# adaLN product in four 32-column tiles of TensorE, moved between early w_in chunks, with w_in quarters inside the attention loop and rotary angles made first

**Profiler page.** How to read it: one execution, slowest core, us unless ns; L and a number is a source line. 1 busy time by engine, 2 the same in 40 slices (tenths; PEclk the granted TensorE clock), 3 DMA queues, 4 the chain that set the end, 5 groups by cost and what they waited for, 6 DMA issues and landing times.

```text
span 1677.7 us, 23818 instructions
## 1 busy us (share of the span) xinstructions
PE 1606.8 (96%) x8289; PEld 1257.9 (75%) x8290; DVE 1390.3 (83%) x1660; ACT 1066.5 (64%) x1120; POOL 27.3 (2%) x20
## 2 busy tenths in 40 slices
PE   7599998979999999999999999999999999999996
PEld 3387744547888888888888888888888888888885
DVE  3754635366999999999999999999999999999997
ACT  1245523224777777777777777777777777777773
POOL 0500000000000000000000000000000000000000
PEclk9799998988999999999999999999999999999999
DMA  8654465443988998888888888999889888888892
GB/s 318 198 201 160 154 213 200 150 153 105 324 319 307 322 322 303 304 322 322 319 323 322 322 321 320 322 315 322 316 309 323 320 300 309 323 321 321 321 322 109
DMA packets 232625, 468.76 MB, mean 279 GB/s; under 512 B 5837, under 2 KB 6426, under 8 KB 232378
## 3 DMA queue, kind: packets, MB, share of 16 engines
q1 hardware_dynamic: 232266, 467.28, 78.1%
q10 hardware_dynamic: 336, 1.18, 0.2%
HBM read 467.40 MB, written 1.05 MB: 279 GB/s over the span
## 4 chain that ended last, share of the span: by engine, by line
PE 92%; DVE 5%; ACT 1%; DMA 1%; issue 1%; SPq 0%; DVEq 0%; ACTq 0%
PE ps L762 21%; PE ps L764 21%; PE ps L763 21%; PE ps L741 5%; PE ps L540 5%; PE pss L783 4%; PE pss L540 2%; PE ps L773 2%; PE pss L556 2%; PE ps L750 2%; PE pss L558 2%; PE pss L557 2%; PE ps L556 1%; DMA ring<-in_w_ada_dram 1%; PE ps L558 1%; PE ps L557 1%
## 5 line engine op out<-in xcount | busy, mean ns | idle before, releaser
L974 ACT ACTIVATE w_hi<-ring 128x2048 fp32r<-128x2048 f32 x384 | 735.9, 1917 | 241.1 <-PE ps L764 213.4
L1325 DVE TENSOR_TENSOR w_lo<-ring,w_hi 128x2048 fp32r<-128x2048 f32 x384 | 868.5, 2282 | 3.7 <-PE ps L764 3.7
L762 PE MATMUL ps<-w_hi,xe_hi 128*128 128x512 f32 x1024 | 423.8, 414 | 0.0
L763 PE MATMUL ps<-w_lo,xe_hi 128*128 128x512 f32 x1024 | 399.1, 390 | 0.0
L764 PE MATMUL ps<-w_hi,xe_lo 128*128 128x512 f32 x1024 | 399.0, 390 | 0.0
L764 PEld LDWEIGHTS ps<-w_hi,xe_lo 128*128 128x128 f32 x1024 | 192.2, 188 | 41.0
L763 PEld LDWEIGHTS ps<-w_lo,xe_hi 128*128 128x128 f32 x1024 | 192.7, 188 | 39.0
L762 PEld LDWEIGHTS ps<-w_hi,xe_hi 128*128 128x128 f32 x1024 | 193.4, 189 | 36.4
L762 PE MATMUL ps<-w_hi,aT_hi 128*128 128x512 f32 x512 | 208.2, 407 | 0.0
L764 PE MATMUL ps<-w_hi,aT_lo 128*128 128x512 f32 x512 | 200.3, 391 | 0.0
L763 PE MATMUL ps<-w_lo,aT_hi 128*128 128x512 f32 x512 | 199.1, 389 | 0.0
(11 more groups left out here) (229 smaller groups left out, 1673.4 us busy)
## 6 DMA issues: line engine op xcount, KB each, us to landing
ring<-in_w_exp_dram SPq DMA_DIRECT2D x192, 2048.0 KB, 8.0
ring<-in_w_ada_dram SPq DMA_DIRECT2D x12, 2048.0 KB, 7.9
ring<-in_w_in_dram SPq DMA_DIRECT2D x11, 2048.0 KB, 7.9
ring<-in_w_proj_a_dram SPq DMA_DIRECT2D x2, 2048.0 KB, 7.6
ring<-in_w_out_dram SPq DMA_DIRECT2D x2, 2048.0 KB, 7.6
ring<-in_w_proj_b_dram SPq DMA_DIRECT2D x1, 2048.0 KB, 7.7
x<-in_x_dram SPq DMA_DIRECT2D x2, 512.0 KB, 10.1
gt<-in_b_ada_dram SPq DMA_DIRECT2D x2, 512.0 KB, 10.9
```

The lines of the kernel that those rows point to most:

```text
L762: nc.tensor.matmul(dst, hi[:, k, :], w_h, start=(k == 0 and j >= W1_CHUNKS), stop=False)
L763: nc.tensor.matmul(dst, hi[:, k, :], w_l, start=False, stop=False)
L974: nc.scalar.activation(w_hi[:, unit % HI_RING, :], raw_chunk(j)[:, half * HALF_CHUNK:(half + 1) * HALF_CHUNK], ACT.Copy).then_inc(hi_ready, 1)
L1325: nc.vector.tensor_tensor(w_lo[:, unit % LO_RING, :], raw_chunk(j)[:, half * HALF_CHUNK:(half + 1) * HALF_CHUNK], w_hi[:, unit % HI_RING, ...
```

**Old kernel.**

| what | value |
|---|---|
| times of three runs | 1679.13, 1679.68, 1675.89 us, median 1679.13 us |
| profiled execution, its span | 1677.7 us |
| busy in the span | PE 96%, DVE 83%, ACT 64%, POOL 2% |
| 0 to 47 us | first four w_ada products, modulation, h |
| 47 to 145 us | w_in chunks 0 to 6 |
| 156 to 273 us | attention with fills |
| from 398 us on | experts (item loop) |

**Task.**

```python
mod = silu(c) @ w_ada + b_ada                 # c: (1, 1024), w_ada: (1024, 6144)
sh1, sc1, gt1, sh2, sc2, gt2 = split(mod, 6)
h = rmsnorm(x, g_pre_mix) * (1 + sc1) + sh1
z = h @ w_in                                  # w_in: (1024, 5632): q, k, v, u, gate_a, gate_b
q, k = partial_rope(q, positions), partial_rope(k, positions)
o = rmsnorm(diff_attention(q, k, v, lam), g_subln) * 0.8       # 8 heads, two softmaxes each
y_a = o @ w_proj_a
y_b = multiscale_pool(u, w_pool) @ w_proj_b
x = x + gt1 * rmsnorm((sigmoid(gate_a) * y_a + sigmoid(gate_b) * y_b) @ w_out, g_post_mix)
h = rmsnorm(x, g_pre_ffn) * (1 + sc2) + sh2
x = x + gt2 * rmsnorm(moe(h), g_post_ffn)     # top 4 of 32 experts
```

**Patch.**

- The w_ada product uses four tiles of 128 rows x 32 columns of TensorE: contraction blocks 2t and 2t+1 go to tile t, and the four tiles write their partial sums to four groups of 32 partitions of one bank. `silu_rep` repeats each value 32 times instead of 128.
- ScalarE copies that bank to SBUF (`mrow`). A matmul with a constant that is 1 in one row per tile adds the four partial sums: four matmuls with one output column each give columns (`to_columns`), one of 512 columns gives rows repeated over 128 partitions (gates gt1, gt2).
- The eight later w_ada chunks move from the attention loop to between the first seven w_in chunks, in the loads as well. Each attention unit now takes one quarter of a w_in chunk.
- The rotary angles are made right after the first norm of x, and their sine after the second row copy.
- The first quarters are rounded and split between the blocks of h instead of ahead of them.

```diff
-C_COLS = C_FREQ + HALF
+C_ROWS = C_FREQ + HALF
+C_COLS = C_ROWS + P
+TILES = 4
...
+    c[::P // TILES, C_ROWS:C_ROWS + P] = 1.0
...
-CHUNKS = ([("ada", b) for b in ADA_COLS] + [("in", b) for b in range(N_IN)]
-          + [("ada", b) for b in ADA_GATE1 + ADA_COLS2 + ADA_GATE2]
+ADA_LATER = ADA_COLS2 + ADA_GATE1 + ADA_GATE2
+Z_EARLY = 7
+EARLY = [c for b in range(Z_EARLY) for c in (("in", b), ("ada", ADA_LATER[b]))]
+CHUNKS = ([("ada", b) for b in ADA_COLS] + EARLY + [("ada", b) for b in ADA_LATER[Z_EARLY:]]
+          + [("in", b) for b in range(Z_EARLY, N_IN)]
...
-FILLS = ([(("in", b), half) for b in range(Z_EARLY, N_IN) for half in range(2)]
-         + [(("ada", b), None) for b in ADA_GATE1 + ADA_COLS2 + ADA_GATE2])
-FILL_LAST = {c: f for f, (c, _) in enumerate(FILLS)}
-FILL_ACT = NT * (N_IN - Z_EARLY)
...
-            def modulation(n, dst):
-                return product(dst, lambda k: silu_rep[:, k, :], lambda k: chunk(n)[:, k, :], KD)
+            def modulation(n, b):
+                for turn_ in range(KD // TILES):
+                    for tile in range(TILES):
+                        k = tile * (KD // TILES) + turn_
+                        last = nc.tensor.matmul(bank(b)[tile * (P // TILES):(tile + 1) * (P // TILES), :],
+                                                silu_rep[:, k, :], chunk(n)[:, k, :],
+                                                start=(turn_ == 0), stop=(turn_ == KD // TILES - 1))
+                return last
...
+            one_per_tile = consts[:, C_ROWS:C_ROWS + P]
+            def to_columns(row, b, at):
+                for c in range(COLS // P):
+                    last = nc.tensor.matmul(bank(b)[:, at + c:at + c + 1], row[:, c * P:(c + 1) * P],
+                                            one_per_tile[:, 0:1], start=True, stop=True)
+                return last
...
+            def first_columns(n):
+                pe.wait_ge(row_copied, n + 1)
+                to_columns(mrow[:, n % 2, :], 0, 4 * n).then_inc(row_spread, 1)
             for n in range(len(ADA_COLS)):
                 wait_chunk(n)
-                modulation(n, bank(n)).then_inc(mod_done, 1)
+                modulation(n, n).then_inc(mod_done, 1)
                 if n == 1:
                     for j in range(4):
                         pe.wait_ge(xn_ready, NT)
                         turn(xn, x_turned, j, 4 + j)
+                if n >= 1:
+                    first_columns(n - 1)
+            first_columns(len(ADA_COLS) - 1)
+            def later(f):
+                n = CHUNKS.index(("ada", ADA_LATER[f]))
+                wait_chunk(n)
+                if f >= 2:
+                    pe.wait_ge(later_used, f - 1)
+                modulation(n, 6 + f % 2).then_inc(later_done, 1)
+            def spread_later(f):
+                pe.wait_ge(later_copied, f + 1)
+                row = mrow[:, f % 2, :]
+                if ADA_LATER[f] in ADA_COLS2:
+                    last = to_columns(row, 6 + f % 2, 0)
+                else:
+                    last = nc.tensor.matmul(bank(6 + f % 2)[:, :], one_per_tile, row, start=True, stop=True)
+                last.then_inc(later_spread, 1)
...
+                    if c >= 1 and quarter == 1:
+                        spread_later(c - 1)
+                later(c)
+            spread_later(Z_EARLY - 1)
+            later(Z_EARLY)
+            spread_later(Z_EARLY)
...
+                elif j >= 2:
+                    pe.wait_ge(later_used, Z_EARLY + 1)
...
-            def fill(f):
-                c, half = FILLS[f]
-                if half is not None:
-                    if f % 2 == 0 and f >= 2:
-                        pe.wait_ge(fill_act, f)
-                    for quarter in range(2 * half, 2 * half + 2):
-                        split_quarter(QUARTERS * (Z_EARLY + f // 2) + quarter, hT_hi, hT_lo, lambda tt: bank(6 + tt))
-                    return
-                n = CHUNKS.index(c)
-                wait_chunk(n)
-                if f < FILL_ACT + 2:
-                    pe.wait_ge(fill_act, FILL_ACT)
-                else:
-                    pe.wait_ge(fill_dve, f - 1 - FILL_ACT)
-                modulation(n, bank(6 + f % 2)).then_inc(fill_done, 1)
+            def late_quarter(i):
+                if i % QUARTERS == 0 and i:
+                    pe.wait_ge(gates_copied, NT * i // QUARTERS)
+                split_quarter(LATE_QUARTER + i, hT_hi, hT_lo, lambda tt: bank(6 + tt))
...
-                    fill(i)
+                    late_quarter(i)
                 if 1 <= i <= UNITS:
                     turn_probs(i - 1)
                 if i >= 2:
                     values(i - 2)
 
-            fill(UNITS - 1)
+            late_quarter(UNITS - 1)
...
-            for q in range(Q_RING):
-                rounded_quarter(q)
+            for n in range(len(ADA_COLS)):
+                act.wait_ge(mod_done, n + 1)
+                if n >= 2:
+                    act.wait_ge(row_spread, n - 1)
+                copy(mrow[:, n % 2, :], bank(n)).then_inc(row_copied, 1)
+                if n == 1:
+                    act.wait_ge(ang_ready, 1)
+                    nc.scalar.activation(cs[:, :, :, :], ang[:, 0:2, :, :], ACT.Sin).then_inc(trig_ready, 1)
             for j in range(4):
                 act.wait_ge(hT_ready, 2 * j + 2)
                 copy(hT_hi[:, 2 * j:2 * j + 2, :], hT[:, 2 * j:2 * j + 2, :]).then_inc(hT_hi_ready, 1)
-            act.wait_ge(ang_ready, 1)
-            nc.scalar.activation(cs[:, :, :, :], ang[:, 0:2, :, :], ACT.Sin).then_inc(trig_ready, 1)
+                if j < Q_RING:
+                    rounded_quarter(j)
+            def later_row(f):
+                act.wait_ge(later_done, f + 1)
+                if f >= 2:
+                    act.wait_ge(later_spread, f - 1)
+                else:
+                    act.wait_ge(row_spread, len(ADA_COLS))
+                copy(mrow[:, f % 2, :], bank(6 + f % 2)).then_inc(later_copied, 1)
...
+                later_row(b)
+            later_row(Z_EARLY)
...
+            def gates_out(b):
+                act.wait_ge(quarter_done, LATE_QUARTER + QUARTERS * (b + 1))
+                for tt in range(NT):
+                    copy(gates[:, tt, b * COLS:(b + 1) * COLS], bank(6 + tt)).then_inc(gates_copied, 1)
             for i in range(UNITS + 2):
+                if 1 <= i < UNITS - Q_RING + 1:
+                    rounded_quarter(LATE_QUARTER + Q_RING + i - 1)
                 if i < UNITS:
                     exponents(i)
-                if i < FILL_ACT:
-                    first = QUARTERS * Z_EARLY + 2 * i + Q_RING
-                    if first < PA_QUARTER:
-                        rounded_quarter(first)
-                    if i % 2:
-                        b = i // 2
-                        act.wait_ge(quarter_done, QUARTERS * (Z_EARLY + b + 1))
-                        for tt in range(NT):
-                            copy(gates[:, tt, b * COLS:(b + 1) * COLS], bank(6 + tt)).then_inc(fill_act, 1)
-                    if first + 1 < PA_QUARTER:
-                        rounded_quarter(first + 1)
+                if i % QUARTERS == 0 and 0 < i < UNITS:
+                    gates_out(i // QUARTERS - 1)
...
-            def row_to_columns(row, cols):
-                for j in range(COLS // P):
-                    last = nc.vector.tensor_tensor_reduce(junk[:, j * P:(j + 1) * P], row[:, j * P:(j + 1) * P], ident,
-                                                          1.0, 0.0, ALU.mult, ALU.add, cols[:, j:j + 1])
-                return last
...
-            for n in range(len(ADA_COLS)):
-                dve.wait_ge(mod_done, n + 1)
-                step(row_to_columns(bank(n), mod2[:, 4 * n:4 * n + 4]))
-                if n == len(ADA_COLS) - 2:
-                    for q in range(Q_RING):
-                        split_rest(q)
-            modulation(0, mod2[:, :], R_BADA, R_GPM)
-            modulate(x_turned, 0, hT_ready, range(2))
...
+            dve.wait_ge(row_spread, len(ADA_COLS))
+            modulation(0, bank(0)[:, 0:2 * KD], R_BADA, R_GPM)
+            modulate(x_turned, 0, hT_ready, range(2))
+            for j in range(4):
+                modulate(x_turned, 0, hT_ready, range(2 * j + 2, min(2 * j + 4, KD)))
+                dve.wait_ge(hT_ready, 2 * j + 2)
+                dve.wait_ge(hT_hi_ready, j + 1)
+                nc.vector.tensor_tensor(hT_lo[:, 2 * j:2 * j + 2, :], hT[:, 2 * j:2 * j + 2, :],
+                                        hT_hi[:, 2 * j:2 * j + 2, :].bitcast(F32), ALU.subtract).then_inc(hT_lo_ready, 1)
+                if j < Q_RING:
+                    split_rest(j)
...
+            def use_later(f):
+                dve.wait_ge(later_spread, f + 1)
+                b, src = ADA_LATER[f], bank(6 + f % 2)
+                if b in ADA_COLS2:
+                    j = b - ADA_COLS2[0]
+                    nc.vector.tensor_copy(mod2[:, 4 * j:4 * j + 4], src[:, 0:4]).then_inc(later_used, 1)
+                else:
```

(104 more changed lines are left out.)

**After the run.** Change in run time: +0.29%.

| | before | after |
|---|---|---|
| median, range | 1678.22 us (1674.42 to 1680.72, 17 runs) | 1683.01 us (1678.56 to 1685.3, 17 runs) |
| ratio of the changed kernel to the one before | | 1.0029, 95% interval 1.0021 to 1.0038 |
| profiled execution, its span | 1677.7 us | 1676.7 us |
| first w_in matmul starts | 47.39 us | 39.78 us |
| pooling product starts (the seven early w_in chunks are done) | 150.24 us | 162.69 us |

The account below looks back on a forecast made before the run. The prediction took TensorE to bound both changed stages, by its work in attention and one hole at the start. Terms -16 - 8 - 35 + 14 + 7 + 2 = -36, and a further -4, gave 1639 us, range 1618 to 1670.

Parts of the forecast that it names:

- The product in four tiles: Later w_ada products between early w_in chunks: a quarter of 7.13 us, 1.8 us each if tiles run at once; 14 us.
- The strongest way to the other side: Rival: tiles sharing all 128 rows run one after another, 57 us return instead of 14, about 1690 us; slower overall 0.09.
- The start: First w_ada products, awaited by VectorE for 14.9 us, become short and loads set the pace: about 8 us back.
- The attention unit at 4.8 us: Attention loop without w_ada products: an estimated 4.8 us a unit, 77 us for sixteen, against 111.5 us; -35 us.
- The tail: Behind the last attention unit a whole product falls away: by estimate a further -4 us.
- The hole at the start: TensorE's 16.5 us wait for the fourth quarter's rest, behind the rotary angles on VectorE, goes: about -16 us.
- the matmuls that add the tiles: Between early w_in chunks, matmuls adding the tiles' partial sums cost 7 us.
- a few small waits, 2 us: Loads between early w_in chunks, at 200 GB/s, can carry 15 MB more with small waits: +2 us.

**Why the prediction was wrong, and where it was right.**

The forecast was 1639 us, a gain of some 40 us; the kernel took 1683.0 us against 1678.2 before, a loss of 0.29%. The direction was wrong, and so was the range of 1618 to 1670 us.

**Main cause.** The work that left attention did go, but the order of ScalarE's and VectorE's work in the new loop kept TensorE waiting in its place. In the attention loop TensorE was busy for 71.8 of 102.9 us at a mean granted clock of 0.83, before for 110.2 of 111.6 us at 1.00. With two edits of order in that loop (the split of the next w_in quarter behind the mask and combine, the gate copies ahead of the exponents) the same kernel took 1643.8 us, and with two more ahead of attention 1634.8 us, with every product, copy and load of the change still in it. So 39 of the 48 us that order cost were in the loop.

**The product in four tiles: right.** It was said to take a quarter if the tiles run at once, 1.8 us. It took 1.92 us where the full-width product took 7.13 us. The Trainium skill, TensorEngine Tiling (Array Packing), Overview, gives "Up to 4×" for a dimension of at most 32; this trace agrees, with 3.7. The strongest way to the other side, that tiles over the same 128 rows run one after another and the kernel loses 11 us, therefore did not happen; the loss had another cause, which the forecast did not name as a rival.

**The start: right.** About 8 us were forecast from the shorter first products. The first w_in matmul started at 39.78 us instead of 47.39. The loads set the pace there, as forecast: TensorE waited 12.6 us for w_ada chunks, in three waits.

**The attention unit at 4.8 us: the step that failed.** It cost most. The forecast took 3.6 us from the scores to the last exponent and let turn, weighting and splits follow. In the changed loop VectorE's program has the split ahead of the mask (in the kernel before it stood behind mask and combine), and the split waits for ScalarE's rounding, which stands behind the last unit's results. So 1.07 us of rounding and 1.23 us of split are in series with each unit: scores done at 202.1 us, mask at 204.27. The exponents, on the other hand, are not in the chain of their own unit: they run beside the combine of the unit before, and with the split moved it takes 3.5 us from the scores to the turn. A plain unit took 6.0 us, and one with gate copies longer, since the copies wait behind mask and exponents. TensorE waits 5.3 us for them, three times, and then runs a quarter at the lower clock level (5.3 us instead of 2.7, granted clock 0.50). Attention with its tail went from 131.1 to 121.0 us, -10 instead of the -39 of the forecast. Both orders can be read in the diff. With the split alone moved the kernel took 1653.7 us and two units 8.0 us: the 4.8 us were possible, and even too high. Of these 29 us, 22 were idle time of TensorE and 7 came with the clock. With the gate copies alone moved it took 1670.2 us.

**The tail: too large.** The forecast gave 4 us for the product behind the last unit. From the end of the last scores to the start of w_proj_a it was 19.5 us before and 18.1 us after, so 1.4 us came back.

**The hole at the start: also failed.** TensorE's wait of 16.5 us for the rotary angles went, as forecast, but the stage behind it did not get 16 us back: between the first w_in matmul and the pooling product TensorE stood idle for 17.4 us before and for 12.0 us after. The stage grew by 20.1 us. Of that 16.7 us are the eight products (seven of 1.92 us, the last of 3.2 at a mean clock of 0.58), and by estimate 7 us the matmuls that add the tiles, 0.8 us each at the full clock, where the forecast had 14 and 7 us. What remains, about -4 us, should have been -14. The change had also moved VectorE's wait for the small vectors to ahead of the splits (TensorE waited 5.7 us), put the second w_in chunk behind those vectors in the loads, and set chunk 7 behind two more w_ada chunks, while ScalarE waits for it in order before it hands over the results of chunk 6 (9.2 us of wait). With the chunk loaded ahead of the vectors and the wait moved the kernel took 1678.5 us; with chunk 7 rounded later, 1677.4 us. The term "a few small waits, 2 us" for the loads was the one mis-sized here. It was drawn from the mean of the stage, 200 GB/s. In the middle of the stage the loads did keep up, at 299 GB/s. At its start they did not: with the second chunk loaded earlier TensorE still waits 5.0 us for the third one, behind a stretch of 11.5 us at 387 GB/s with a DMA share of 1.05.

**1634.8 us against the forecast of 1639 us: partly luck.** With all four orders mended the total comes near the forecast, but its terms miss in both directions. Attention with its tail takes 81.3 us, 50 less than before where 39 were forecast, and the stage of the early w_in chunks is 11 us longer than before where 7 were.

**What stays open.** The borders of the stages explain 2.3 of the 4.8 us between the medians. In other kernels with the same code ahead of attention that part ended 2.5 to 3.8 us later than in this profile, while the part behind attention was 3.3 us shorter in this profile than before, for a reason that no run shows. GpSimd's part in the start was not tried by itself.

**What to carry to other kernels.**

When work is taken from beneath a busy engine, the engines that feed it come into view: walk one iteration through each engine's program order, and ask for each call that is ahead of the latency chain whether its result is due in this iteration or three later. A prefetch step (rounding, splitting the next weights) belongs behind the chain's step, not ahead of it; here one moved call was worth 29.4 us. In the same way, each wait that a change moves ahead in an engine's program holds all that comes behind it, so the moved waits are to be costed like moved work. And a stage's mean GB/s does not say that its first loads come in time: here they kept up in the middle of the stage and not at its start.

**What the runs showed of the hardware beyond the forecast.**

The old hole was not long for the angles' own work. Before, their chain on VectorE ran from 52.6 to 72.0 us beside GpSimd; in the changed kernel the same instructions ran from 21.7 to 24.7 us, with GpSimd idle. First step of it, before and then after, with GpSimd's instruction of that time:

```profile
52.19 4.42 POOL L1568 TENSOR_TENSOR v<-v,b1p 32x2048 f32<-32x2048 f32 x1
52.57 4.06 DVE L1168 CAST pos_f<-pos_i 128x2 f32<-128x2 int32 x1
```

```profile
21.68 0.16 DVE L1181 CAST pos_f<-pos_i 128x2 f32<-128x2 int32 x1
```

Two elements a partition took 4.06 us with GpSimd at work and 0.16 us without. The Trainium skill, SBUF — State Buffer, Who interferes with whom, says that VectorE and GpSimd share a pair of ports, and that when a VectorE instruction in a two-port mode (a cast can be one) meets GpSimd, the first to issue holds the pair for its whole instruction while the other blocks; the ends at 56.61 and 56.63 us agree with that. The splits of w_in quarters slow down too: up to 5.1 us beside GpSimd, 1.2 us otherwise.
